# The unit tiles of the step matrices: set by VectorE, one level ahead, or by ScalarE before its first level

**Trace summary.** One profiled execution on the slowest core, in us unless ns is written; L12 is line 12 of the kernel. 1 busy time (PEld: TensorE's weight loads), 2 busy tenths in 40 slices (PEclk: granted clock), 3 DMA queues, 4 the chain that ended last, 5 costly groups with the idle time before them and its releaser, 6 DMA issues.

```text
span 1733.3 us, 35956 instructions
## 1 busy us (share of the span) xinstructions
PE 1603.2 (92%) x13836; PEld 1451.2 (84%) x13836; DVE 1289.2 (74%) x1753; ACT 1057.6 (61%) x1618; POOL 0.2 (0%) x4
## 2 busy tenths in 40 slices
PE   6967886899998987899999999999999999999996
PEld 6944785899997966799899899899898898898995
DVE  5676235655544765799899888898998998998995
ACT  4453534444434634677677677777777777776773
POOL 0000000000000000000000000000000000000000
PEclk9976998999998998999999999999999999999998
DMA  8300002354443303599899899899899899999992
GB/s 329 111 1 1 4 4 111 129 186 181 184 158 116 143 34 134 196 366 366 315 366 368 316 362 370 311 369 361 316 366 357 329 363 341 341 366 334 349 366 99
DMA packets 71957, 425.37 MB, mean 245 GB/s; under 512 B 8128, under 2 KB 8128, under 8 KB 37712
## 3 DMA queue, kind: packets, MB, share of 16 engines
q1 hardware_dynamic: 71888, 424.38, 65.5%
HBM read 423.30 MB, written 1.05 MB: 245 GB/s over the span
## 4 chain that ended last, share of the span: by engine, by line
PE 56%; DVE 3%; issue 2%; ACT 1%; DVEq 0%; ACTq 0%
PE bank L156 17%; PE bank L157 17%; PE bank L158 17%; PE bank L1595 2%; DVE scratch L1778 1%; PE bank L1619 1%; DVE w_low L153 1%; PE bank L1638 1%; ACT w_high L150 0%; DVE y_low L153 0%; PE bank L1848 0%; DVE scratch L1916 0%; PE bank L1844 0%; DVE scratch L1784 0%; PE bank L1587 0%
## 5 line engine op out<-in xcount | busy, mean ns | idle before, releaser
L153 DVE TENSOR_TENSOR w_low<-ring,w_high 128x1024 fp32r<-128x1024 f32 x801 | 951.2, 1219 | 161.7 <-ACT w_high L150 161.6
L150 ACT ACTIVATE w_high<-ring 128x1024 fp32r<-128x1024 f32 x801 | 810.7, 1051 | 99.1 <-PE bank L158 81.8
L156 PE MATMUL bank<-w_high,slots_high 128*96 128x256 f32 x1792 | 514.7, 287 | 1.2 <-DVE slots_low L153 1.2
L158 PE MATMUL bank<-w_high,slots_low 128*96 128x256 f32 x1792 | 500.7, 279 | 0.0
L157 PE MATMUL bank<-w_low,slots_high 128*96 128x256 f32 x1792 | 500.6, 279 | 0.0
L156 PEld LDWEIGHTS bank<-w_high,slots_high 128*96 128x96 f32 x1792 | 291.0, 162 | 18.0 <-issue 2.2
L157 PEld LDWEIGHTS bank<-w_low,slots_high 128*96 128x96 f32 x1792 | 289.4, 161 | 14.7
L158 PEld LDWEIGHTS bank<-w_high,slots_low 128*96 128x96 f32 x1792 | 290.2, 162 | 0.0
L156 PE MATMUL bank<-x_high,w_high 128*128 128x256 f32 x760 | 220.2, 290 | 32.4 <-PEq L958 11.5
L157 PE MATMUL bank<-x_low,w_high 128*128 128x256 f32 x760 | 218.4, 287 | 0.0
L158 PE MATMUL bank<-x_high,w_low 128*128 128x256 f32 x760 | 218.4, 287 | 0.0
(11 more groups left out here) (309 smaller groups left out, 1658.8 us busy)
## 6 DMA issues: line engine op xcount, KB each, us to landing
ring<-in_w_moe SPq DMA_DIRECT2D x224, 1024.0 KB, 7.2
ring<-in_w_moe SPq DMA_DIRECT2D x224, 512.0 KB, 7.3
ring<-in_w_ffn SPq DMA_DIRECT2D x22, 1536.0 KB, 6.3
ring<-in_w_in SPq DMA_DIRECT2D x15, 1536.0 KB, 6.6
ring<-in_w_out SPq DMA_DIRECT2D x6, 1536.0 KB, 6.3
scratch<-in_x SPq DMA_DIRECT2D x2, 512.0 KB, 4.0
out_y<-scratch SPq DMA_DIRECT2D x2, 512.0 KB, 3.9
const<-in_const SPq DMA_DIRECT2D x1, 948.0 KB, 13.3
```

Source lines behind the costliest of these rows:

```text
L150: return nc.scalar.activation(dst, src, ACT.Copy)
L153: return nc.vector.tensor_tensor(dst, src, high.bitcast(f32), sub)
L156: nc.tensor.matmul(out, left[0], right[0], start=start, stop=False, **flags)
L158: return nc.tensor.matmul(out, left[1], right[0], start=False, stop=stop, **flags)
```

**Timings so far.**

- time, median of 3 runs: 1733.98 us (1733.01 to 1737.95)
- time of the profiled execution: 1735.07 us
- span of the profiled execution: 1733.3 us
- TensorE busy, share of the span: 1603.2 us, 92%
- VectorE busy, share of the span: 1289.2 us, 74%
- ScalarE busy, share of the span: 1057.6 us, 61%
- mean granted clock of TensorE: 0.964

**Computes.**

```python
def rwkv7_scan(r, w, k, v, a, b, reverse):
    def step(state, inp):
        r_t, w_t, k_t, v_t, a_t, b_t = inp
        sa = jnp.einsum('bhvk,bhk->bhv', state, a_t)
        new = state * w_t[:, :, None, :] + sa[..., None] * b_t[:, :, None, :] + v_t[..., None] * k_t[:, :, None, :]
        read = state if reverse else new
        return new, jnp.einsum('bhvk,bhk->bhv', read, r_t)
    ...
    _, out = lax.scan(step, init, xs, reverse=reverse)
```

**Change tried.** ScalarE no longer writes identity tiles into the step tiles: its two copies at the start of the block and its ten copies between the grams and the levels of the first pair are gone. VectorE writes all twelve: those of level 0 at the start of the block, those of level 1 after its work on the grams of the first pair, and those of level n + 1 after it has put in the blocks of level n. The waits on `steps_set` stay as they are.

```diff
             @block.scalar
             def _(act):
-                def set_steps(n):
-                    for q in range(2):
-                        nc.scalar.activation(slots[q]["steps"][n], eye, ACT.Copy).then_inc(steps_set, 1)
-
-                set_steps(0)
                 for s in range(0, NCH, 2):
...
-                    if s == 0:
-                        for n in range(1, len(LEVELS)):
-                            set_steps(n)
                     for n in range(len(LEVELS)):
...
+                def unit_steps(n):
+
+                    for q in range(2):
+                        nc.vector.tensor_copy(slots[q]["steps"][n], eye).then_inc(steps_set, 1)
+
                 def set_step(n, q, src):
 
                     return nc.vector.copy_predicated(dirs(slots[q]["steps"][n]), both(f"level{LEVELS[n]}").bitcast(u32), src)
 
+                unit_steps(0)
                 for s in range(0, NCH, 2):
...
+                    if s == 0:
+                        unit_steps(1)
                     for n in range(1, len(LEVELS)):
                         for q in range(2):
                             dve.wait_ge(level_done[q], len(LEVELS) * (s // 2) + n)
...
+                        if s == 0 and n < len(LEVELS) - 1:
+                            unit_steps(n + 1)
```

**Outcome.** New time over old: 0.998, so close to no change.

| | time, median | runs | range |
|---|---|---|---|
| before | 1734.57 us | 14 | 1731.83 to 1737.95 us |
| after | 1731.68 us | 14 | 1726.66 to 1737.28 us |

The ratio after to before is 0.998, with a 95% interval of 0.9971 to 0.999, so the change took 1.7 to 5.0 us off (interval times 1734.6 us), 2.9 us by the medians. Timed once more in a later series, beside 22 runs of before (median 1735.60 us), the same changed kernel had a median of 1734.40 us in 12 runs, ratio 0.9997 with an interval of 0.9986 to 1.0007. So the times alone give a gain of 1 to 3 us that is not well resolved. Single runs spread over 6.1 us before and 10.6 us after. What the change does has to be read from the trace of its stretch.

A forecast was written before the change was run, and what follows sets the result against it. TensorE's six levels, and once ScalarE, were taken to set the pace; removing the 3.02 us stand (second reading 2.16 us), less 0 to 0.4 us, gains 1.8 to 3.0, say 2.5 us: 1731.5 us, range 1729.3 to 1734.3.

The forecast's parts named there:

- TensorE's 3.02 us would go: Before level 1 in the first pair, TensorE's wait behind ScalarE's ten copies vanishes: 3.02 us, the gain's upper bound.
- block barriers pass the loss through to the end: Barriers fence the block, so whatever TensorE loses inside it the whole kernel loses.
- the two copies at the block's start cost nothing on either engine: At the block's start, the two identity copies cost nothing before or after, since the first gram ends later.
- a pair of identity copies on VectorE at 0.7 to 0.9 us: VectorE's added copies: 0.35 to 0.45 us per 512 columns, 0.7 to 0.9 us a pair, estimated from 1024 columns.
- the rival: Copies of 0.69 us delay the step over 1 us in four levels; with pauses, 1736 us; no chance of its own.
- 0 to 0.4 us of loss between the levels: Four VectorE pairs between first-pair levels fit the idle time or miss by a tenth each: 0 to 0.4 us lost.
- a second reading: Second pair's ten step tiles take 15.40 us, the first's 17.56: gain 2.16 us, as issue pauses may return.
- The size that the prediction gave, 2.5 us: Whole change: the terms sum to a gain of 1.8 to 3.0 us, say 2.5.

The follow-up runs named there:

- two kernels with no stand: Kernel before with ScalarE's ten copies moved into its idle gaps: 1733.87 us; changed kernel with VectorE's ten copies all made ahead of the levels: 1733.74 us.
- the four without one: Changed kernel, 1731.68 us, and again, 1734.40 us; kernel before with ScalarE's copies in idle gaps, 1733.87 us; changed kernel with VectorE's copies ahead of levels, 1733.74 us.

**Why the prediction came out as it did.**

The main cause of the measured outcome: before, ScalarE's ten identity copies, 5.30 us, stood in its queue in front of its first copy of ZX (the tile that every level multiplies), and TensorE stood still for 3.02 us until that copy came. After the change this stand is 0, and the stretch of the levels around it, from VectorE's first to its tenth masked copy, takes 15.24 us in place of 17.56 us, or 15.66 us in a second profile: 2.3 and 1.9 us. With ten copies put back on ScalarE, and nothing else, the stand was 3.02 us again. With the ten copies left on ScalarE but moved into its idle gaps it was 0 as well. And twenty or thirty copies in that place made it 8.36 and 13.70 us; twenty added 6.3 us to the kernel's time against no copies there, and thirty 13.7 us against ten.

- The prediction said that TensorE's 3.02 us would go and that block barriers pass the loss through to the end. Both held. The block's end moved by 3.1 us between the profiles of before and after, 0.7 us of which was there before the block began. Each ten copies more in front of the first level, from ten to twenty to thirty, made the block 5.6 us longer for 5.34 us of stand. With twenty (against none) and thirty (against ten) what the stretch of the levels grew by, 20.6 us in sum, came out as 20.0 us of time. For the 3.02 us themselves the times do not show it: the kernel with ten copies put back, stand and all, ran 0.9 us under the kernel before (an interval of 3.6 us under to 0.7 us over), and 0.3 to 0.4 us over two kernels with no stand.
- It said that the two copies at the block's start cost nothing on either engine. This held: VectorE made them by 164.11 us and idled 1.25 us more before the first gram.
- It priced a pair of identity copies on VectorE at 0.7 to 0.9 us, from one copy of 1024 columns in 0.687 us. A pair took 0.74 to 0.76 us. The Trainium skill, "VectorE: DVE Perf Modes", section "Mode 2×_2P — use both read ports for one tensor", says that a copy with one source, from SBUF to SBUF, handles two elements a cycle in fp32 too, and that from PSUM this is not possible. The traces agree: ten copies of 512 columns from SBUF took 3.43 us, 0.34 us each, where a copy of 512 columns from PSUM took 0.69 us. At 0.34 us a copy the rival, with copies of 0.69 us each and the step tile late by over 1 us in four levels, did not come about.
- It allowed 0 to 0.4 us of loss between the levels, as the pairs of copies would fit there or miss by a tenth. The loss was 0, the lower end. It held a pair of copies against VectorE's tightest idle time between levels in the second pair of chunks, 0.64 us. In the first pair of chunks VectorE had a further 0.73 us or more of idle time after each pair of copies, because in this trace each level of the first slot comes with a pause of TensorE of about 0.8 us (2.18 us from the masked copy at 184.49 us to the one at 186.67 us, where 1.34 us is the time without a pause). Where no such pause came, the fit was as close as the prediction feared. It is seen in the kernels with twenty and thirty copies put back. With twenty, VectorE's two identity copies ended at the moment when the level was done and ScalarE began to copy its ZX, at 199.74 us, and TensorE shows no wait between 198 and 204.5 us:

```profile
198.99 0.74 DVE L911 COPY scratch<-const 128x512 f32<-128x512 f32 x2
199.74 0.74 DVE L915 COPY_PREDICATED scratch<-const,bank 128x512 f32<-128x512 uint32 x1
...
199.74 1.03 ACT L889 ACTIVATE scratch<-bank 128x1024 f32<-128x1024 f32 x1 [0.37 <-PE bank L802]
```

- It took the 15.40 us of the same levels in the second pair of chunks as a second reading of what the first pair would need. The measured 15.24 us is near it, but partly by luck: that same code of the second pair took 15.40 to 16.80 us in eight traces. The size that the prediction gave, 2.5 us, is 0.2 to 0.6 us above what the stretch shows, 1.9 to 2.3 us, and that difference rests on a single trace of the kernel before.
- The time, predicted at 1731.5 us and measured at 1731.68 us, agrees better than the sum deserved. This is luck: 12 later runs of the same kernel had a median of 1734.40 us, 0.1 us above the range of the prediction, and 1.2 us under before as timed beside it. Of the 2.9 us between the first medians some 2 are the stand; the rest is not explained by anything that the change touches, and single runs of the changed kernel spread over 10.6 us.

What stays open is what sets TensorE's pauses of issue. They keep step with packets on an instruction queue, by the numbers of the last section, but no run was made to try this cause.

**What to carry to other kernels.**

Work that nobody waits for still costs when it stands in an in-order queue ahead of work that somebody waits for. Look for the engine's next result on the chain and ask what is queued in front of it; moving the work a few lines up, into the same engine's idle time, took the stand away here as well as giving it to another engine did, and the times do not tell the two apart. When the effect is 2 us of 1734, traces of the stretch say more than a dozen times, but take more than one, and look at a second copy of the same code in the same trace first, to learn how much that stretch scatters on its own.

**What the runs showed of the hardware.**

**The clock falls in a long stand, and not in a short one.** The table of stretches of the kernel with thirty copies put back: us, busy time and (instructions) of PE, PEld, DVE, ACT and POOL, granted clock, DMA share, GB/s.

```profile
184.00:186.00 2.00, 1.62 (x74) 1.38 (x64) 1.09 (x2) 2.00 (x5) 0.00 (x0) 1.00 0.03 8
186.00:199.00 13.00, 0.00 (x0) 0.00 (x0) 1.03 (x3) 12.94 (x25) 0.00 (x0) 0.68 0.00 0
199.00:203.00 4.00, 3.68 (x92) 3.68 (x96) 0.64 (x1) 1.82 (x3) 0.00 (x0) 0.50 0.01 4
203.00:207.00 4.00, 4.00 (x164) 4.00 (x160) 2.23 (x5) 2.27 (x3) 0.00 (x0) 0.83 0.02 4
207.00:215.00 8.00, 7.22 (x307) 6.70 (x301) 4.44 (x9) 4.46 (x6) 0.00 (x0) 1.00 0.02 4
```

TensorE did nothing from 186 to 199 us and came back at 0.50, that is 1.2 GHz, for over 4 us; its first eight matmuls took 0.52 us in place of 0.37 us. With twenty copies and a stand of 8.36 us the clock was 0.61 from 194 to 198 us:

```profile
194.00:198.00 4.00, 4.00 (x123) 4.00 (x119) 0.74 (x1) 1.48 (x2) 0.00 (x0) 0.61 0.02 4
```

With a stand of 3.02 us, before and with ten put back, it stayed at 1.00. The two levels right behind the stand, from their first matmul to the masked copy of the second slot, took 3.10 us with ten, 4.74 us with twenty and 5.40 us with thirty (199.32 to 204.72 us). So the slow clock cost up to 1.64 and 2.30 us there. With thirty that is more than the 1.56 us by which the stretch grew, against ten, beyond the stand.

**TensorE's pauses keep step with the packets of an instruction queue.** The DMA view of the kernel after, 182 to 202 us, in 40 slices of 0.5 us:

```profile
GB/s 0 0 33 0 0 0 0 0 0 33 0 0 0 0 0 0 33 0 0 0 0 0 0 33 0 0 0 0 0 0 33 0 0 0 0 0 0 33 0 0
...
q8 instruction: 6, 0.10, 1.8%
```

Each 33 is a packet of that queue. One arrives every 7 slices, 3.5 us, and the stretch has one pause of about 0.8 us in each such time: from one first-slot masked copy to the next it is 3.52, 3.49, 3.44 and 3.45 us, where two levels without a pause take 2.68 us. In the kernel before no packet came for 6 us around the stand:

```profile
GB/s 0 16 0 33 0 0 0 0 0 0 0 0 0 0 0 33 0 0 0 0 0 0 33 0 0 0 0 0 0 33 0 0 0 0 0 0 33 0 0 0
```

The first level behind that stand came after 1.34 us and the next after 1.60 us, 0.26 us over; in the kernel after, each level of the first slot is 0.76 to 0.84 us over. With twenty put back no packet came for 11 us, and four levels behind the stand followed each other in 1.40 to 1.45 us, with no pause:

```profile
GB/s 0 16 0 33 0 0 0 0 0 0 0 0 0 0 0 0 0 0 0 0 0 0 0 0 0 0 33 0 0 0 0 0 0 0 33 0 0 0 0 0
```

So a stand may be paid back in part by pauses that it saves. Take from each stretch the stand, and with twenty and thirty the 1.64 and 2.30 us of slow clock. Then the four kernels with a stand keep 14.54, 15.22, 14.01 and 14.48 us, and the four without one 15.24, 15.66, 15.59 and 16.24 us, about 1.1 us more on average. That would make a stand of 3.02 us worth some 2 us, as the stretch shows. It is one trace for each kernel. That the packets cause the pauses, and that a stand saves some, are readings and were not tried.
